# A two-layer hybrid backbone on 8 cores: the first head's gating chain in two token units, its value units in four PSUM banks and among the last projection tiles

## The chip, the cores and the metric

One Trainium2 chip, 8 NeuronCores. Each core runs the same program on one element of the batch; the cores exchange nothing. The metric is the device time of one execution in microseconds, that of the slowest core. A core has TensorE (PE, its weight loads are listed as PEld), VectorE (DVE), ScalarE (ACT), GpSimd (POOL), which here also starts the weight loads, and SyncE (SP), which starts the other loads and the stores. Every engine runs its own instruction list in order, and the lists are tied to each other by semaphores.

## The reference

A core holds 256 context tokens and 2048 latent tokens of width 1024 (2304 tokens in all). Layer 0 is a gated linear recurrence with 16 heads, run in both directions:

```
q, v, zf, zb, g = split(h @ w_in, 5)
q = silu(q)
f = lb + (1 - lb) * sigmoid(z)          # for zf and zb
logf = log(f);  k = 1 - f
# chunk by chunk, per head and direction:
b = cumsum(logf)
o = (q * exp(b)) @ S + masked(q exp(b) . k exp(-b)) @ v
S = exp(b_last) * S + (k * exp(b_last - b)).T @ v
y = (rms(o_f + o_b) * silu(g)) @ w_out;  x = x + gate * y
```

Layer 1 is a second recurrence (RG-LRU) with a short convolution; the change does not touch it.

## The kernel before, in words

Tokens lie along the free dimension in 18 tiles of 128. The stages follow each other: a prologue (modulation rows, normalisation, transposing the normalised tokens into `hT0`), the 16 heads of layer 0, a middle stage with the output projection of layer 0, and layer 1.

**Projections of a head.** Four quantities (q, the two gate inputs, the output gate) times five token blocks (`TBS`: 512, 512, 512, 512, 256 tokens) make 20 projection tiles, numbered t = 0 to 19, of 8 matmuls each (`pe_proj`, line 717). They alternate between PSUM banks 0 and 1, so tile k waits until tile k-2 has been evicted by ACT (`act_evict`: silu at lines 1123 and 1127, tanh at line 1132). For head 0 the tiles 0 to 11 run between the last transposes of the prologue (`pe_norm`, line 587; copied out by ACT at line 1045), and tiles 12 to 19 open `pe_heads`.

**The gating chain of a head.** It works on two token units (`TU`): unit 0 has token tiles 0 to 7 (projection tiles 0 to 7 feed it), unit 1 has tiles 8 to 17 (projection tiles 8 to 19). For each unit: ACT takes the logarithm (`act_ln`, line 1153), DVE makes four cumulative sums (`dve_scan`, lines 1539, 1541, 1528, 1530) and four small end values (`dve_ends`, lines 1551 to 1554), ACT makes four exponentials (`act_exp`, lines 1159 to 1163), DVE makes four products for Q and four for K (`dve_QK`: `dve_Q` line 1575, `dve_K` line 1584). After both units, POOL and ACT make the rates (`pool_rates`, `act_rates` line 1170).

**Value units.** A pair of heads shares values, made in 9 units of two token tiles: 16 matmuls into PSUM bank 2 (`pe_v`, line 732), then one DVE copy into `vT` (`dve_v`, line 1508). Unit k waits for the copy of unit k-1 (`v_v`), as there is one bank.

**The loop.** `pe_heads`, `act_heads`, `dve_heads` and `pool_heads` run over s = -1 to 15. Step s holds the projections and gating chain of head s+1 and the scores, states and output of head s. In steps s >= 0 the chain of head s+1 is spread over the projections: `act_ln` of unit 0 behind tile 7, `act_exp` of unit 0 behind tile 12. In step s = -1 (head 0, nothing to attend to yet) the order is written out apart:

- PE: tiles 12 to 19, then value units 0 to 8, then tile 0 of head 1.
- ACT: evictions of tiles 12 to 19, `act_ln` of units 0 and 1, `act_exp` of units 0 and 1, `act_rates`, then the evictions of head 1.
- DVE: scan and ends of unit 0, the same of unit 1, value copies 0 to 8, Q and K of unit 0, Q and K of unit 1.
- POOL: the load of head 1's projection weights (`load_wq`, line 459) once all 20 tiles of head 0 are done, `pool_rates`, the load of the next value weights (`load_wv`, line 464) once all 9 value units are done.

**Waits that matter here.** The eviction of head 1's tile 0 waits for the Q products of unit 0 (`v_Q` >= 4, as it overwrites `qs`), those of tiles 1 and 2 for the K products (`v_K` >= 4); PE's tile 2 of head 1 waits for the first of these evictions. The first key transposes of head 0 (`pe_kt`, line 747) wait for all K products, the first scores (`pe_scores`, lines 785 to 790, banks 6 and 7) for all Q and K products. State matmuls use banks 4 and 5, the transposes of the prologue used banks 4 to 7.

Of the kernel before, what the change touches and what calls it, by code (L numbers as in the profile page):

```python
# [62 lines left out]
def build_nc():  # L63
# [23 lines left out]
    with contextlib.ExitStack() as st:  # L87
# [18 lines left out]
        pb = [ps_all[:, i * 512:(i + 1) * 512] for i in range(8)]  # L106
# [600 lines left out]
        def pe_proj(e, h, bi, i):  # L707
# [10 lines left out]
                              start=(kc == 0), stop=(kc == 7))  # L718
            mm.then_inc(p_pj, 1)

        def pe_v(e, g, u, wm):
            k = 9 * g + u
            if u == 0:
                e.wait_ge(ld_wv, 16 * (g + 1))
            if k > 0:
                e.wait_ge(v_v, k)
            if wm > 0:
                e.wait_ge(v_wm, wm)
            for cc in range(2):
                n = 2 * u + cc  # L730
                for kc in range(8):
                    mm = e.matmul(pb[2][:, cc * 256:(cc + 1) * 256], lhsT=hT0[:, kc, n * 128:(n + 1) * 128], rhs=wv[:, kc, :],  # L732
                                  start=(kc == 0), stop=(kc == 7))
            mm.then_inc(p_v, 1)

# [32 lines left out]
        def pe_scores(e, h, q):  # L768
            blk, c2_ = SCU[q]
            bk = pb[6 + q % 2]  # L770
            if q == 0:
                e.wait_ge(v_Q, 8 * h + 8)
                e.wait_ge(v_K, 8 * h + 8)
            if q < 2:
                if h > 0:
                    e.wait_ge(v_ro, 5 * (h - 1) + 1 + q)
                    if q == 0:
                        e.wait_ge(a_rl, 5 * h)
            else:
                e.wait_ge(v_P, 9 * h + q - 1)  # L780
            Q, K = QQ[h % 2], KK[h % 2]
            n0 = TBS[blk][0] // 128 + c2_
            for cc in range(2):
                t0, o0 = (n0 + cc) * 128, cc * 256
                e.matmul(bk[:, o0 + 64:o0 + 128], lhsT=K[:, 0, t0:t0 + 128], rhs=Q[:, 0, t0 + 64:t0 + 128], start=True, stop=True)
                e.matmul(bk[:, o0 + 128:o0 + 192], lhsT=K[:, 1, t0:t0 + 128], rhs=Q[:, 1, t0:t0 + 64], start=True, stop=True)
            for cc in range(2):
                t0, o0 = (n0 + cc) * 128, cc * 256
                e.matmul(bk[0:64, o0:o0 + 64], lhsT=K[:, 0, t0:t0 + 64], rhs=Q[:, 0, t0:t0 + 64], start=True, stop=True)
                mm = e.matmul(bk[64:128, o0 + 192:o0 + 256], lhsT=K[:, 1, t0 + 64:t0 + 128], rhs=Q[:, 1, t0 + 64:t0 + 128],  # L790
                              start=True, stop=True)
            mm.then_inc(p_sc, 1)
# [55 lines left out]
        def pe_heads(e):  # L848
            for s in range(-1, NH):
                hp, ha = s + 1, s  # L850
                vu = v_units(s)
                for t in range(20):
                    if hp < NH and (hp > 0 or t >= 12):
                        pe_proj(e, hp, t // 4, t % 4)
                    if ha < 0:
                        continue
                    if t in KT_AT:
                        u = KT_AT.index(t)
                        pe_kt(e, ha, u)
                        for q in SCB[u]:  # L860
                            pe_scores(e, ha, q)
                    if t in M_AT:
                        m = 2 * M_AT.index(t)
                        pe_M(e, ha, m)
                        pe_M(e, ha, m + 1)
                    if t == 9:
                        pe_vu(e, s, vu, 0)
                    if t == 14:
                        pe_vu(e, s, vu, 1)
                    if t == 17 and ha < 8:  # L870
                        pe_wm(e, ha)
                    if t % 4 == 3 and t >= 7 and ha == NH - 1:
                        pe_rows(e, t // 4 - 1)
                if ha < 0:
                    for g, u in vu:
                        pe_v(e, g, u, 0)
                    continue
                pe_M(e, ha, 8)
                pe_vu(e, s, vu, 2)
                pe_out_block(e, ha, 0)  # L880
                pe_out_block(e, ha, 1)
                pe_out_block(e, ha, 2)
                pe_ss(e, ha, 0)
                pe_out_block(e, ha, 3)
                pe_ss(e, ha, 1)
                pe_out_block(e, ha, 4)
                pe_vu(e, s, vu, 3)
                pe_ss(e, ha, 2)
                pe_ss(e, ha, 3)
                pe_vu(e, s, vu, 4)  # L890
                pe_ss(e, ha, 4)
# [252 lines left out]
        def act_ln(e, h, u):  # L1144
            e.wait_ge(a_ev, 20 * h + (8 if u == 0 else 20))
            if 0 < h < 9 and u == 1:
                e.wait_ge(st_wm, 16 * h)
                e.wait_ge(p_wm, h)
            if h == 0 and u == 0:
                e.wait_ge(n_hb, 18)  # L1150
            if h > 0:
                e.wait_ge(v_Q, 8 * h - 4 + 4 * u)
            e.activation(out=lu[u], in_=su[u], func=AF.Ln, scale=c1v[:, h:h + 1], bias=c0v[:, h:h + 1]).then_inc(a_ln, 1)  # L1153

        def act_exp(e, h, u):
            e.wait_ge(v_scan, 8 * h + 4 * u + 4)
            e.wait_ge(v_ex, 8 * h + 4 * u + 4)
            w = TU[u][1] * 128
            e.activation(out=lu[u][:, 0:w], in_=du[u][:, 0:w], func=AF.Exp).then_inc(a_E, 1)  # L1159
            e.activation(out=lu[u][:, w:2 * w], in_=du[u][:, w:2 * w], func=AF.Exp, scale=-1.0).then_inc(a_E, 1)  # L1160
            e.wait_ge(a_E, 8 * h + 4 * u + 2)
            e.activation(out=du[u][:, 0:w], in_=du[u][:, 0:w], func=AF.Exp, scale=-1.0).then_inc(a_E, 1)
            e.activation(out=du[u][:, w:2 * w], in_=du[u][:, w:2 * w], func=AF.Exp).then_inc(a_E, 1)
# [34 lines left out]
        def act_heads(e):  # L1198
            for s in range(-1, NH):
                hp, ha = s + 1, s  # L1200
                for t in range(20):
                    if hp < NH and (hp > 0 or t >= 12):
                        act_evict(e, hp, t // 4, t % 4)
                    if ha < 0:
                        continue
                    if t == 7 and hp < NH:
                        act_ln(e, hp, 0)
                    if t == 12 and hp < NH:
                        act_exp(e, hp, 0)
                    if t in KT_AT:  # L1210
                        act_kt(e, ha, KT_AT.index(t))
                    if t % 4 == 3 and t >= 7 and ha == NH - 1:
                        act_rows(e, t // 4 - 1)
                if ha < 0:
                    act_ln(e, hp, 0)
                    act_ln(e, hp, 1)
                    act_exp(e, hp, 0)
                    act_exp(e, hp, 1)
                    act_rates(e, hp)
                    continue  # L1220
                if hp < NH:
                    act_ln(e, hp, 1)
                act_sq(e, ha, 0)
                act_sq(e, ha, 1)
                act_rstd(e, ha, 0)
                act_sq(e, ha, 2)
                act_rstd(e, ha, 1)
                act_sq(e, ha, 3)
                act_rstd(e, ha, 2)
                act_sq(e, ha, 4)  # L1230
                if hp < NH:
                    act_exp(e, hp, 1)
                act_rstd(e, ha, 3)
                act_rstd(e, ha, 4)
                if hp < NH:
                    act_rates(e, hp)
# [266 lines left out]
        def dve_v(e, g, u):  # L1503
            k = 9 * g + u
            e.wait_ge(p_v, k + 1)
            if g >= 2:
                e.wait_ge(p_o, 5 * (2 * g - 2))
            e.tensor_copy(out=vT[g % 2][:, 2 * u:2 * u + 2, :], in_=pb[2].rearrange("p (c v) -> p c v", v=256)).then_inc(v_v, 1)  # L1508

        def dve_mask(e, h, bi):  # L1510
            for q in SCB[bi]:
# [6 lines left out]
        def dve_scan(e, h, u):  # L1518
            dve_scan_half(e, h, u, 0)
            dve_scan_half(e, h, u, 1)  # L1520
# [35 lines left out]
        def dve_QK(e, h, u):  # L1556
            dve_Q(e, h, u)
            dve_K(e, h, u)
# [39 lines left out]
        def dve_heads(e):  # L1598
            for s in range(-1, NH):
                hp, ha = s + 1, s  # L1600
                vu = v_units(s)
                if ha < 0:
                    dve_scan(e, hp, 0)
                    dve_ends(e, hp, 0)
                    dve_scan(e, hp, 1)
                    dve_ends(e, hp, 1)
                    for g, u in vu:
                        dve_v(e, g, u)
                    dve_QK(e, hp, 0)
                    dve_QK(e, hp, 1)  # L1610
                    continue
                dve_mask(e, ha, 0)
# [214 lines left out]
```

## Time and profile before

| | us |
|---|---|
| median of 3 runs | 2216.06 |
| lowest, highest | 2086.45, 2220.74 |
| the profiled execution | 2075.58 |
| its span on the slowest core (core 6) | 2074.0 |
| span on the other cores | 2063.9 to 2073.5 |
| busy PE / DVE / ACT / POOL | 1640.6 / 1517.8 / 1371.4 / 390.1 |
| mean granted TensorE clock, slowest core | 0.907 |

The profile shows one execution, on its slowest core; start times are microseconds from the span's start. A row of the timeline has start, duration, engine, line and operation, output and input, the count of merged instructions, and in brackets the idle time of the engine before it with what ended it. A row of the chain of waits has start, duration, engine and line.

### The profile page before, as it was taken

To read this page: it belongs to the slowest core of one execution; us is meant where nothing else is said; L and a number is where in the kernel's file an instruction comes from. 1 tells how busy PE (TensorE), PEld (TensorE's weight loads), DVE (VectorE), ACT (ScalarE), POOL (GpSimd) and SP (SyncE) were. 2 spreads that over 40 slices of the span, in tenths; PEclk is the share of its full clock that TensorE was granted. 3 is DMA by queue.
4 is the path that set the end of the run, shared out by engine and by line. 5 is a ranking of instruction groups with operands and counts; after the bars stand their busy time and mean duration, and the time that the engine had idled before them with its cause. 6 is when DMAs were issued, how large, how long until landed. Compare 5 with 4: busy or idle time off the path is not lost.

```text
span 2074.0 us, 34675 instructions; the slowest of 8 cores (2063.9 to 2074.0 us)
## 1 busy us (share of the span) xinstructions
PE 1640.6 (79%) x10341; PEld 870.7 (42%) x10496; DVE 1517.8 (73%) x1958; ACT 1371.4 (66%) x1727; POOL 390.1 (19%) x732
## 2 busy tenths in 40 slices
PE   2768888988889888889883879977868777776787
PEld 0335555645555455555542434432323232222333
DVE  2837677676786777777766346638999999998787
ACT  2745667666676677676664223349999999998822
POOL 1002122221222122222122200002232332313000
PEclk9789999999999999999996589988988989898889
DMA  9311331223412122221115066521323132314437
GB/s 191 106 21 32 58 69 32 43 53 59 68 32 47 29 38 49 38 42 21 25 38 88 2 147 201 187 26 18 44 31 51 21 51 31 46 21 131 113 93 217
DMA packets 121701, 135.42 MB, mean 65 GB/s; under 512 B 98064, under 2 KB 98192, under 8 KB 117418
## 3 DMA queue, kind: packets, MB, share of 16 engines
q0 software_dynamic: 42208, 54.53, 17.5%
q1 hardware_dynamic: 76240, 70.28, 11.8%
q10 hardware_dynamic: 3072, 8.39, 1.3%
q8 instruction: 90, 1.47, 0.3%
q14 instruction: 91, 0.75, 0.1%
HBM read 155.82 MB, written 36.08 MB: 93 GB/s over the span
## 4 chain that ended last, share of the span: by engine, by line
PE 38%; issue 22%; DVE 18%; ACT 17%; DMA 2%; POOLq 2%; DVEq 1%; POOL 1%; ACTq 0%; SPq 0%
PE ps L717 17%; PE ps L615 6%; PE ps L634 5%; DVE arena L1740 3%; ACT arena L1153 2%; ACT L1123 2%; ACT arena L1322 2%; DVE arena L1575 2%; DVE arena L1662 2%; POOLq L434 2%; ACT arena L1325 2%; PE ps L696 1%; ACT arena L1159 1%; DVE arena L1541 1%; DVE arena L1584 1%
## 5 line engine op out<-in xcount | busy, mean ns | idle before, releaser
L717 PE MATMUL ps<-arena 128*128 128x512 bf16 (+1 forms) x2488 | 540.8, 369 | 60.2 <-ACT arena L1123 50.3
L717 PEld LDWEIGHTS ps<-arena 128*128 128x128 bf16 x2560 | 244.7, 100 | 306.4 <-issue 100.8
L482 POOL TENSOR_SCALAR arena<-arena,small 128x128 bf16<-128x128 f32 x544 | 191.7, 377 | 601.1 <-DVE arena L1500 349.7
L972 PE MATMUL ps<-arena 128*128 128x512 bf16 (+1 forms) x628 | 174.2, 395 | 57.4 <-ACT arena L1284 51.7
L913 PE MATMUL ps<-arena 128*128 128x512 bf16 (+1 forms) x630 | 154.8, 411 | 69.7 <-DVE arena L1667 65.8
L1132 ACT ACTIVATE arena<-ps 128x512 f32<-128x512 f32 (+1 forms) x160 | 86.7, 551 | 167.7 <-PE ps L717 167.2
L1284 ACT ACTIVATE arena<-ps,rgvh 128x512 f32<-128x512 f32 (+1 forms) x320 | 180.1, 654 | 10.5 <-PE ps L972 6.7
L1500 DVE SCALAR_TENSOR_TENSOR arena<-arena,small,ps 128x128 f32<-128x128 f32 x512 | 144.5, 341 | 52.0 <-PE ps L764 48.5
L732 PE MATMUL ps<-arena 128*128 128x256 bf16 x1152 | 144.4, 281 | 37.7 <-DVE arena L1508 37.6
L1516 DVE TENSOR_TENSOR arena<-ps,mask 128x512 bf16<-128x512 f32 x144 | 93.2, 683 | 103.4 <-PE ps L790 103.3
L615 PE MATMUL ps<-arena 128*128 128x512 bf16 x562 | 128.5, 385 | 11.1 <-DMA arena<-o 9.8
L732 PEld LDWEIGHTS ps<-arena 128*128 128x128 bf16 x1152 | 111.7, 100 | 60.6 <-issue 41.4
L913 PEld LDWEIGHTS ps<-arena 128*128 128x128 bf16 x640 | 68.3, 108 | 157.4 <-issue 112.4
L514 POOL TENSOR_TENSOR arena<-arena 128x2048 f32<-128x2048 f32 x14 | 63.4, 4531 | 364.5 <-DVE arena L1716 364.5
L949 PE MATMUL ps<-arena 128*128 128x512 bf16 x498 | 116.3, 385 | 18.7 <-ACT arena L1299 17.7
L972 PEld LDWEIGHTS ps<-arena 128*128 128x128 bf16 x640 | 53.0, 103 | 178.0 <-issue 169.2
L634 PE MATMUL ps<-arena 128*128 128x512 bf16 x502 | 115.0, 386 | 9.6 <-DVE arena L1468 6.9
L1662 DVE SCALAR_TENSOR_TENSOR arena<-ps,rgv,arena 128x2047 f32<-128x2047 f32 (+1 forms) x42 | 98.1, 2335 | 17.6 <-ACT arena L1243 17.6
L1740 DVE SCALAR_TENSOR_TENSOR arena<-arena 128x2304 f32<-128x2304 f32 x32 | 81.7, 2555 | 34.3 <-ACT arena L1325 34.3
L1734 DVE SCALAR_TENSOR_TENSOR arena<-arena 128x2304 f32<-128x2304 f32 x32 | 95.3, 3013 | 6.9 <-ACT arena L1284 6.9
L1539 DVE TENSOR_TENSOR_SCAN arena<-mk,arena 128x512 f32<-128x512 bf16 (+1 forms) x32 | 43.4, 1358 | 73.1 <-ACT arena L1153 73.1
L1575 DVE SCALAR_TENSOR_TENSOR arena<-arena,small 128x512 bf16<-128x512 f32 (+1 forms) x128 | 95.9, 810 | 0.0
(179 smaller groups left out, 3236.5 us busy)
## 6 DMA issues: line engine op xcount, KB each, us to landing
arena<-hgw POOLq DMA_DIRECT2D x16, 1024.0 KB, 9.9
arena<-adaw POOLq DMA_DIRECT2D x12, 1024.0 KB, 10.2
arena<-x SPq DMA_DIRECT2D x4, 2048.0 KB, 36.3
arena<-rgw POOLq DMA_DIRECT2D x32, 256.0 KB, 6.9
arena<-x SPq DMA_DIRECT2D x16, 512.0 KB, 5.4
x<-arena SPq DMA_DIRECT2D x16, 512.0 KB, 3.0
arena<-x SPq DMA_DIRECT2D x64, 128.0 KB, 3.9
out<-arena ACTq DMA_DIRECT2D x64, 128.0 KB, 2.9
```

The source lines that it names most:

```text
L482: e.tensor_scalar(out=Sbf[di][:, n, :], in0=Tst[di][(j - 1) % 4], scalar1=RV[d][:, n:n + 1], scalar2=1.0, op0=ALU.mult, op1=ALU.mult).then ...
L615: mm = e.matmul(pb[MB[k % 4]], lhsT=lhs, rhs=wo0[:, ec, half * 512:(half + 1) * 512], start=(ec == 0), stop=(ec == 15))
L634: mm = e.matmul(bk, lhsT=lhs, rhs=wo1[:, ec, half * 512:(half + 1) * 512], start=(ec == ecs[0] and ec in (0, 14)), stop=(ec == ecs[-1] and ...
L717: mm = e.matmul(pb[k % 2][:, 0:sz], lhsT=wq[:, kc, i * 128:(i + 1) * 128], rhs=hT0[:, kc, s0:s0 + sz], start=(kc == 0), stop=(kc == 7))
L732: mm = e.matmul(pb[2][:, cc * 256:(cc + 1) * 256], lhsT=hT0[:, kc, n * 128:(n + 1) * 128], rhs=wv[:, kc, :], start=(kc == 0), stop=(kc == 7))
L913: mm = e.matmul(XL[:, s0:s0 + sz], lhsT=wx[c % 2][:, kc, :], rhs=hT1[:, kc, s0:s0 + sz], start=(kc == 0), stop=(kc == 7))
L972: mm = e.matmul(PU[u % 3][:, 0:sz], lhsT=axb[hh % 2][:, (axi * 2 + d) * 2 + ic, ao * 128:(ao + 1) * 128], rhs=xcb[hh % 2][:, ic, s0:s0 + s ...
L1284: e.activation(out=dst[:, s0:s0 + sz], in_=PU[u % 3][:, 0:sz], func=AF.Tanh, bias=rgvh[:, c, 2 * axi + d:2 * axi + d + 1], scale=0.5).then ...
L1500: e.scalar_tensor_tensor(out=t, in0=Tst[di][(j - 1) % 4], scalar=RV[d][:, n:n + 1], in1=src, op0=ALU.mult, op1=ALU.add).then_inc(v_T, 1)
L1575: e.scalar_tensor_tensor(out=Q[:, half], in0=q4[:, half], scalar=nc1v[:, h:h + 1], in1=e1[:, g], op0=ALU.mult, op1=ALU.mult).then_inc(v_Q, 1)
L1662: mm = e.scalar_tensor_tensor(out=xc[:, 256 + lo:NT + hi], in0=XL[:, 256 + lo + sh:NT + hi + sh], scalar=cw, in1=xc[:, 256 + lo:NT + hi], ...
L1740: e.scalar_tensor_tensor(out=RT[i % 2], in0=RA[i % 3], scalar=1.0, in1=RT[i % 2], op0=ALU.add, op1=ALU.mult).then_inc(r_v, 1)
```

## The change

Only step s = -1 of the head loops and the value units of heads 0 and 1 (k < 9) change.

- The nine first value units go round the four banks 2, 4, 5, 6. Unit k waits for the copy of unit k-4 rather than k-1. Units 1 to 8 also wait until ACT has copied all 18 transposes (`n_ev` >= 18), and the first scores wait for all nine copies (`v_v` >= 9).
- PE issues value units 0 to 3 behind projection tiles 13, 15, 17 and 18, and units 4 to 8 behind tile 19.
- ACT takes the logarithm of unit 0 behind the eviction of tile 12 and the exponentials of unit 0 behind that of tile 16; logarithm and exponentials of unit 1 follow tile 19.
- DVE: scan and ends of unit 0, copies 0 and 1, Q and K of unit 0, copies 2 to 5, scan and ends of unit 1, copies 6 to 8, Q and K of unit 1.

```diff
+        def v_bank(k):
+            return pb[(2, 4, 5, 6)[k % 4]] if k < 9 else pb[2]
+
         def pe_v(e, g, u, wm):
             k = 9 * g + u
             if u == 0:
                 e.wait_ge(ld_wv, 16 * (g + 1))
-            if k > 0:
-                e.wait_ge(v_v, k)
+            if k > 3:
+                e.wait_ge(v_v, k if k >= 9 else k - 3)
             if wm > 0:
                 e.wait_ge(v_wm, wm)
+            if 0 < k < 9:
+                e.wait_ge(n_ev, 18)
...
-                    mm = e.matmul(pb[2][:, cc * 256:(cc + 1) * 256], lhsT=hT0[:, kc, n * 128:(n + 1) * 128], rhs=wv[:, kc, :],
+                    mm = e.matmul(v_bank(k)[:, cc * 256:(cc + 1) * 256], lhsT=hT0[:, kc, n * 128:(n + 1) * 128], rhs=wv[:, kc, :],
...
             if q == 0:
+                e.wait_ge(v_v, 9)
                 e.wait_ge(v_Q, 8 * h + 8)
...
                     if ha < 0:
+                        if t in (13, 15, 17, 18):
+                            pe_v(e, 0, (13, 15, 17, 18).index(t), 0)
                         continue
...
                 if ha < 0:
-                    for g, u in vu:
-                        pe_v(e, g, u, 0)
+                    for u in range(4, 9):
+                        pe_v(e, 0, u, 0)
                     continue
...
                     if ha < 0:
+                        if t == 12:
+                            act_ln(e, 0, 0)
+                        if t == 16:
+                            act_exp(e, 0, 0)
                         continue
...
                 if ha < 0:
-                    act_ln(e, hp, 0)
                     act_ln(e, hp, 1)
-                    act_exp(e, hp, 0)
                     act_exp(e, hp, 1)
                     act_rates(e, hp)
...
                 if ha < 0:
                     dve_scan(e, hp, 0)
                     dve_ends(e, hp, 0)
+                    dve_v(e, 0, 0)
+                    dve_v(e, 0, 1)
+                    dve_QK(e, hp, 0)
+                    for u in range(2, 6):
+                        dve_v(e, 0, u)
                     dve_scan(e, hp, 1)
                     dve_ends(e, hp, 1)
-                    for g, u in vu:
-                        dve_v(e, g, u)
-                    dve_QK(e, hp, 0)
+                    for u in range(6, 9):
+                        dve_v(e, 0, u)
                     dve_QK(e, hp, 1)
```

## Rows read from the trace of the kernel before

**Rows 1.** Spans and granted clocks of the cores: slowest and fastest core

```profile
core 6: 2074.0 us, clock 0.907
core 7: 2063.9 us, clock 0.907
```

**Rows 2.** Chain of waits, first 350 us: start, duration, engine and line

```profile
160.37 2.08 DVE arena L1575 x3
...
163.82 0.61 ACT arena L1123
...
229.23 0.61 ACT arena L1123
...
294.58 0.61 ACT arena L1123
```

**Rows 3.** Timeline of ACT, step s = -1

```profile
108.94 0.60 ACT L1123 ACTIVATE arena<-ps 128x512 f32<-128x512 f32 x1 [1.13 <-PE ps L717]
110.67 0.60 ACT L1132 ACTIVATE arena<-ps 128x512 f32<-128x512 f32 x1 [1.13 <-PE ps L717]
...
118.02 0.39 ACT L1127 ACTIVATE arena<-ps 128x256 bf16<-128x256 f32 x1 [0.77 <-PE ps L717]
118.42 1.28 ACT L1153 ACT_TABLE_LOAD   x1
119.72 4.51 ACT L1153 ACTIVATE arena<-arena,small 128x2048 f32<-128x2048 f32 x2
127.10 1.06 ACT L1159 ACTIVATE arena<-arena 128x1024 f32<-128x1024 f32 x1 [2.87 <-DVE small L1554]
...
130.16 1.04 ACT L1163 ACTIVATE arena<-arena 128x1024 f32<-128x1024 f32 x1
133.17 1.27 ACT L1159 ACTIVATE arena<-arena 128x1280 f32<-128x1280 f32 x1 [1.97 <-DVE small L1554]
...
138.03 0.22 ACT L1170 ACTIVATE small<-small 128x36 f32<-128x36 f32 x1
```

**Rows 4.** Timeline of DVE, step s = -1

```profile
121.91 1.23 DVE L1539 TENSOR_TENSOR_SCAN arena<-mk,arena 128x512 f32<-128x512 bf16 x1 [17.38 <-ACT arena L1153]
...
126.91 1.49 DVE L1539 TENSOR_TENSOR_SCAN arena<-mk,arena 128x640 f32<-128x640 bf16 x1
...
132.99 0.68 DVE L1508 CAST arena<-ps 128x512 bf16<-128x512 f32 x1
...
159.72 2.73 DVE L1575 SCALAR_TENSOR_TENSOR arena<-arena,small 128x512 bf16<-128x512 f32 x4
162.36 2.49 DVE L1584 SCALAR_TENSOR_TENSOR arena<-arena 128x512 bf16<-128x512 f32 x4
```

**Rows 5.** Timeline of PE, the value units of step s = -1

```profile
117.48 1.91 PE L732 MATMUL ps<-arena 128*128 128x256 bf16 x16
133.82 3.57 PE L732 MATMUL ps<-arena 128*128 128x256 bf16 x16 [14.43 <-DVE arena L1508]
...
157.09 1.91 PE L732 MATMUL ps<-arena 128*128 128x256 bf16 x16 [0.94 <-DVE arena L1508]
```

**Rows 6.** Timeline of ACT, step s = 0: logarithm of unit 0 between evictions

```profile
177.16 1.28 ACT L1153 ACT_TABLE_LOAD   x1
...
180.57 1.28 ACT L1123 ACT_TABLE_LOAD   x1
181.86 0.60 ACT L1123 ACTIVATE arena<-ps 128x512 f32<-128x512 f32 x1
```

**Rows 7.** Head 1's weight load: POOL's issue, then landing times over 16 heads

```profile
118.19 0.53 POOL L459 DMA_DIRECT2D arena<-hgw  x1 [77.84 <-PE ps L717]
...
DMA to landing us min/median/max: 8.1/9.9/14.0
```

**Rows 8.** Stretches about one head step long: busy times, granted clock, DMA

```profile
426.00:491.00 65.00, 56.04 (x464) 35.33 (x471) 47.98 (x93) 43.72 (x58) 14.21 (x40) 0.99 0.26 47
491.00:557.00 66.00, 56.57 (x444) 34.17 (x449) 47.60 (x92) 43.42 (x57) 15.34 (x42) 0.94 0.32 54
```

More of the change, by code:

```diff
@@ L1507, in dve_v @@
                 e.wait_ge(p_o, 5 * (2 * g - 2))
-            e.tensor_copy(out=vT[g % 2][:, 2 * u:2 * u + 2, :], in_=pb[2].rearrange("p (c v) -> p c v", v=256)).then_inc(v_v, 1)
+            e.tensor_copy(out=vT[g % 2][:, 2 * u:2 * u + 2, :], in_=v_bank(k).rearrange("p (c v) -> p c v", v=256)).then_inc(v_v, 1)
         def dve_mask(e, h, bi):
```

## The prediction, made before the changed kernel ran

> **What bounds the kernel now.** I read the spans of the cores first [rows 1]: core 6 ends last, 10.1 us behind core 7 at the same mean clock, so a change of a few microseconds is within what cores of one execution differ by. Then the chain of waits [rows 2]. The reader is to see in it that the Q products of unit 0 (160.37) release the first eviction of head 1 at 163.82, and that nothing else stands between; the timelines below show what the Q products waited for. From there the loop is regular: the same eviction comes at 163.82, 229.23 and 294.58, 65.41 and 65.35 us apart. Whatever brings the one at 163.82 forward should bring all later work forward by as much, since every load and store behind it is started by a semaphore of that work.
>
> In the timelines of the three engines [rows 3 to 5] the waste shows. PE does value unit 0 at 117.48, right behind tile 19, then is idle for 14.43 us, because DVE's copy 0 stands behind both scans; the copy begins at 132.99. Then PE and DVE alternate in one bank for eight units, 133.82 to 159.0: 1.91 us of matmuls and 0.94 idle while DVE copies, 2.85 a unit [rows 5]. Two of the eight units took 3.57 rather than 1.91 us: after the long idle time PE ran them at the lower level (1.2 GHz), the later ones at 2.4. Q of unit 0 could have begun at 129 (its exponentials were done) and began at 159.72 [rows 4].
>
> **The change, worked out as a schedule.** I replay the new order with the old durations, starting at 108.94, when ACT evicts tile 12 [rows 3]. Nothing ahead of this moves.
>
> Prices. A 512-token tile on PE is 1.73 us (evictions at 108.94 and 110.67 are PE-paced), a 256-token tile half of it, 0.87; a value unit at 2.4 GHz 1.75 when back to back (its row's 1.91 has the pipeline's drain in it) [rows 3, 5]. An eviction is 0.60 or 0.38. A function-table load is 1.28 us with 0.02 before the next instruction [rows 3, 6]. Both logarithms together are 4.51, and DVE follows that of unit 0 at 121.91, so unit 0 is 2.1 and unit 1 about 2.4. Scans and ends: unit 0 from 121.91 to 126.95 is 5.0, unit 1 from 126.91 to 132.99 is 6.1 [rows 4]. Exponentials: 127.10 to 131.20 is 4.1 for unit 0, 133.17 to 138.03 is 4.9 for unit 1. Q and K of unit 0 are 2.65 and 2.4. A copy is 0.6.
>
> - ACT: tile 12 evicted 109.5; table, logarithm 0, table back: 1.30 + 2.11 + 1.29 = 4.7, the same piece that step s = 0 shows as 177.16 to 181.86 [rows 6]. Tile 13 is evicted at 114.2 to 114.8, tile 14 until 115.4.
> - PE meanwhile: tile 13 to 110.6, value unit 0 to 112.3, tile 14 to 114.1; tile 15 waits for the eviction of 13 and runs 115.0 to 116.8, unit 1 to 118.5, tile 16 to 119.4, tile 17 to 120.3, unit 2 to 122.0, tile 18 to 122.9, unit 3 to 124.7.
> - ACT evicts 15 (117.5) and 16 (119.9), then table, exponentials 0, table: 1.30 + 4.1 + 1.29, to 126.7. DVE's scan 0 ended at 113.1 + 5.0 = 118.1, so these exponentials wait for nothing. Evictions of 17 and 18 until 127.5; PE's tile 19 waited 2.4 us for that of 17 and ends at 128.1; eviction of 19 until 128.6.
> - ACT: table (129.9), logarithm 1 (132.4). DVE: copies 0 and 1, Q of unit 0 from 123.4, K until 128.6, copies 2 and 3 until 129.8, copies 4 and 5 as PE delivers units 4 (129.9) and 5 (131.7), until 132.4. So scan 1 begins at 132.5; both of its conditions come together.
> - Scan and ends 1 until 138.6; exponentials 1 until 143.7; rates 0.22; table 1.28; the first eviction of head 1 at 145.1, against 163.82. Its own condition, the Q products of unit 0, is met since 126.1.
>
> The shift is 163.8 - 145.1 = **18.7 us**. In other words the last eviction of head 0 ends 10.2 us later (128.6 instead of 118.4), because ACT now does unit 0's part ahead of it, and what follows it shrinks from 163.8 - 118.4 = 45.4 to 145.1 - 128.6 = 16.5 us, by 28.9.
>
> What is late next? PE ends value unit 8 at about 137 and must then have head 1's weights. POOL starts that load when tile 19 is done: at 118.19 before, about 128.7 now, and it lands 8.1 to 14.0 us later [rows 7], at 136.8 to 142.7. Tiles 0 and 1 of head 1 need 3.5 us, so in the worst case PE has them at 146.2 and the shift loses 1.1 us. The other load of POOL's queue, the next value weights, moves from after unit 8 at 159 to after unit 8 at 137 and is not wanted before the middle of step 0. Q and K of unit 1 follow the copies 6 to 8 and the exponentials and end at 147.5; the first key transposes come 7.6 us behind the first eviction, at 152.7, and the scores after them, so their new wait for nine copies (met at 140.5) costs nothing. The wait for all 18 transposes' copies (met before 107) costs nothing either. Unit 5 of the values uses the bank of unit 1, copied long before; the waits for copies k-4 of units 6 to 8 are met in time. SP has no part in this step.
>
> The Trainium skill, in "ScalarE: Activation LUTs", section "What ACT_TABLE_LOAD costs", speaks against this edit: it puts a switch at 1.28 us for the load and about 1.38 more for a drain, 2.66 in all. By it the four added switches would cost 5.5 us more than in my sum, and the shift would be near 13 us. The load's own time agrees with the row; the 0.02 us behind it shows no drain.
>
> **The sum.** 2075.58 (profiled execution: span 2074.0 and 1.6 around it) - 18.7 = 2056.9. The median of the runs shown, 2216.06, lies 6.8% above that execution, the lowest run, 2086.45, 0.5%. My number is made against the profiled execution; against the lowest run the same shift would read 2068.
>
> **Rivals.**
> - *A. As worked out*, shift 15 to 20 us: 2055 to 2061, best 2057. The regular distance of the steps and prices taken from the same step speak for it. Chance 0.66.
> - *B. PE at the lower level in the new gaps.* DVE's scan 1 now stands behind copies 4 and 5. PE is idle 2.4 us ahead of tile 19; if its clock falls there, tile 19 and units 4 and 5 take 0.87 + 3.3 us more (1.91 to 3.57 each [rows 5]), scan 1 starts 4 us later, and the shift is 14 to 15; a fall also at head 1's first tiles makes it 11: 2061 to 2065. Against it: PE fell after 14.43 us of idle time and not in the 0.94 us gaps; 2.4 lies between, nearer the short ones. The bound, lower level over all of PE's work from 110 on (19 us of it, doubled), would eat the whole 18.7. Chance 0.14.
> - *C. A table switch between evictions stalls for more than its row.* In the sum each of four added switches is 1.30 us; an unseen cost as long as the load again makes 5.1 us more, shift 13.6, 2062. Against it: step 0 goes through the same piece at 4.70 us without a hole [rows 6]. Chance 0.04 (this is what the page's rule would do).
> - *D. The gain is given back later, no difference.* Head 1 begins with something unfinished, such as K products of unit 1 or the weights. It would need 18 us of lateness; the K products end 5 us ahead of need and the weights at worst 1.1 us behind. A late wait elsewhere in step 0 is possible: 2070 to 2078. Chance 0.09.
> - *E. Slower: the denser start lets the granted clock fall in the regular steps.* It decides from 18.7 / 15 = 1.25 us per head step on. Twice that gives 2075.58 + 18.7 = 2094. Against it: stretches of 65 and 66 us with 0.99 and 0.94 of the full clock hold the same PE busy time (56.0 and 56.6 us) [rows 8], so 0.05 of clock is worth about 1 us a step, and the change leaves those steps as they are. Chance 0.05. The remaining 0.02 is for a larger gain than 22 us.
>
> **How the numbers follow.** Predicted is A, 2057. The range for 8 in 10 takes A, B, C and the low part of D, and the difference of the profiled execution to the lowest run at its upper end: 2046 to 2076; at the low end stands half of what the cores of one execution differ by. A 2% change, about what a measurement of this kernel can tell from none, is 41 us. No case but an extreme E or an unknown one reaches it: faster 0.02, same 0.95, slower 0.03.
>
> **What would show it.** In the changed profile: the first eviction of head 1 near 145 (right if 143 to 149), and the next at 65.4 us distance; no PE idle time above 3.5 us between 105 and 145; 16 matmuls of value units at 1.91 us, not 3.57; table loads of 1.28 before the logarithms and exponentials of unit 0 with ACT's piece at 4.7 us; tile 17's eviction near 126.8; scan 1 at 132.5; the weight load issued near 128.7. I am wrong if scan 1 waits for copy 5 by several microseconds (B), if the piece on ACT is longer than 4.7 (C), if the eviction is early but the next ones drift back (D), or if step lengths grow above 66.6 us (E).

## The result and the profile after

The changed kernel took 2065.12 us (median of 9 runs, 2058.25 to 2068.77), the kernel before 2082.56 us beside it. The ratio of the two is 0.9916 with a 95% interval of 0.9896 to 0.9937: 17.5 us faster (0.0084 of 2082.56), within 13 and 22. By the 2% bound that is the same speed; the interval still excludes no change. Forecast were 18.7 us. Executions in which the cores of one die ran at a lower granted clock and took longer are left out of every ratio here, and the set of e9 below had no others.

The profiled execution's spans and clocks, slowest and fastest core, against [rows 1]:

```profile
core 5: 2063.6 us, clock 0.908
core 6: 2047.1 us, clock 0.911
```

The slowest core is now core 5, and it reaches tile 12's eviction at 110.91, 1.97 us later than core 6 did before [rows 3]. So absolute times of the two pages don't compare; I count from tile 12's eviction on the same core. ACT's timeline of core 5 (lines have moved: 1153 is 1161, 1159 to 1163 are 1167 to 1171, the evictions 1123, 1132, 1127 are 1131, 1140, 1135):

```profile
110.91 0.60 ACT L1131 ACTIVATE arena<-ps 128x512 f32<-128x512 f32 x1 [1.13 <-PE ps L717]
111.53 1.28 ACT L1161 ACT_TABLE_LOAD   x1
112.82 2.10 ACT L1161 ACTIVATE arena<-arena,small 128x2048 f32<-128x2048 f32 x1
114.94 1.28 ACT L1140 ACT_TABLE_LOAD   x1
116.23 1.09 ACT L1140 ACTIVATE arena<-ps 128x512 f32<-128x512 f32 x2
...
121.98 1.28 ACT L1167 ACT_TABLE_LOAD   x1
123.28 1.06 ACT L1167 ACTIVATE arena<-arena 128x1024 f32<-128x1024 f32 x1
...
127.29 0.64 ACT L1140 ACTIVATE arena<-ps 128x256 f32<-128x256 f32 x2
128.91 1.28 ACT L1135 ACT_TABLE_LOAD   x1 [0.99 <-PE ps L717]
130.20 0.39 ACT L1135 ACTIVATE arena<-ps 128x256 bf16<-128x256 f32 x1
130.66 1.28 ACT L1161 ACT_TABLE_LOAD   x1
131.96 2.52 ACT L1161 ACTIVATE arena<-arena,small 128x2560 f32<-128x2560 f32 x1
141.21 1.27 ACT L1167 ACTIVATE arena<-arena 128x1280 f32<-128x1280 f32 x1 [6.73 <-DVE small L1564]
...
146.31 1.28 ACT L1131 ACT_TABLE_LOAD   x1
147.60 0.60 ACT L1131 ACTIVATE arena<-ps 128x512 f32<-128x512 f32 x1
```

The first eviction of head 1 comes at 147.60, 36.69 us behind tile 12's; before it was 163.82 - 108.94 = 54.88 on core 6. I call this distance the stretch. From 111.53 to the eviction at 116.23 the interleaved logarithm is what [rows 6] showed: load, 2.1 us, load, eviction, 4.70 from the first load to the eviction. One thing stands out: behind the exponentials (123.28) the tanh evictions of tiles 17 and 18 follow at 127.29 without a load, and the load stands in front of tile 19's silu at 128.91.

PE in the same execution (value units are line 737):

```profile
128.66 8.90 PE L737 MATMUL ps<-arena 128*128 128x256 bf16 x80
138.73 3.61 PE L717 MATMUL ps<-arena 128*128 128x512 bf16 x16 [1.17 <-DMA arena<-hgw]
148.34 9.17 PE L717 MATMUL ps<-arena 128*128 128x512 bf16 x32 [6.00 <-ACT arena L1131]
157.35 0.61 PE L752 MATMUL ps<-ident,arena 128*128 128x128 bf16 x8
```

Five units run back to back in 8.90 us, where one took 2.85 with its wait before. But tiles 0 and 1 of head 1 end at 142.34, PE then has nothing to do for 6.00 us, and the four tiles behind the gap take 9.17 us, at a granted clock of 0.76 (148.34 to 157.35). In the kernel before, the same 32 matmuls stood behind 2.10 us without work. Here are core 6 and then core 4 of that trace:

```profile
164.56 7.07 PE L717 MATMUL ps<-arena 128*128 128x512 bf16 x32 [2.10 <-ACT arena L1123]
```

```profile
164.56 8.75 PE L717 MATMUL ps<-arena 128*128 128x512 bf16 x32 [2.10 <-ACT arena L1123]
```

Five cores were like core 6, at the full 2.4 GHz. Cores 0, 4 and 5 lost 1.7 us there already (granted clock 0.80 on core 4 from 164.50 to 173.20). The key transposes (line 752) now follow the first eviction by 157.35 - 147.60 = 9.75 us, against 7.64 for core 6 before and 9.33 for cores 0, 4 and 5.

I read the same three distances from the timelines of all eight cores; the table has medians over the cores, in us, with the lowest and highest core in brackets. The last distance runs from head 1's first eviction to head 2's, and is step 0.

| kernel, first profile | stretch | first eviction to key transposes | step 0 | stretch + step 0 |
|---|---|---|---|---|
| before | 54.04 (53.16 to 56.54) | 7.65 (7.64 to 9.33) | 65.45 (63.78 to 67.17) | 119.5 |
| changed | 36.67 (36.67 to 36.69) | 9.78 (9.02 to 10.47) | 67.12 (66.47 to 67.80) | 103.8 |

So the change wins 17.4 us in the stretch and loses 1.7 in step 0, 15.7 us together. The remaining 1.8 us to the 17.5 of the runs is less than the trace of one execution can tell (below).

### The profile page after: what moved, and what is told of

It is laid out like the page before. It is cut to its first block, busy times and chain, and to the rows that moved or that the text cites. A ratio compares the mean times of both kernels' runs of the same rounds, so it can differ in the third digit from the quotient of the medians.

```text
span 2063.6 us, 34855 instructions; the slowest of 8 cores (2047.1 to 2063.6 us)
## 1 busy us (share of the span) xinstructions
PE 1668.0 (81%) x10496; PEld 871.7 (42%) x10496; DVE 1518.1 (74%) x1958; ACT 1378.5 (67%) x1731; POOL 388.9 (19%) x732
## 4 chain that ended last, share of the span: by engine, by line
PE 44%; ACT 19%; issue 17%; DVE 14%; DMA 2%; POOLq 1%; DVEq 0%; POOL 0%; ACTq 0%; SPq 0%
PE ps L717 18%; PE ps L615 6%; PE ps L634 5%; PE ps L921 4%; PE ps L980 2%; PE ps L957 2%; ACT arena L1294 2%; DVE arena L1754 2%; ACT arena L1161 2%; ACT L1131 2%; DVE arena L1585 2%; POOLq L434 1%; ACT arena L1167 1%; PE ps L696 1%; ACT arena L1168 1%
## 5 line engine op out<-in xcount | busy, mean ns | idle before, releaser
L717 PE MATMUL ps<-arena 128*128 128x512 bf16 (+1 forms) x2560 | 558.3, 371 | 51.6 <-ACT arena L1131 45.6
L980 PE MATMUL ps<-arena 128*128 128x512 bf16 (+1 forms) x640 | 176.2, 394 | 56.5 <-ACT arena L1294 52.0
L921 PE MATMUL ps<-arena 128*128 128x512 bf16 (+1 forms) x640 | 155.2, 410 | 61.5 <-DVE arena L1681 58.5
L957 PE MATMUL ps<-arena 128*128 128x512 bf16 x512 | 123.1, 397 | 27.1 <-ACT arena L1309 26.9
L615 PE MATMUL ps<-arena 128*128 128x512 bf16 x576 | 129.8, 385 | 7.8 <-DMA arena<-o 7.8
L737 PEld LDWEIGHTS ps<-arena 128*128 128x128 bf16 x1152 | 111.5, 99 | 36.4 <-issue 17.5
L634 PE MATMUL ps<-arena 128*128 128x512 bf16 x512 | 116.4, 388 | 8.5 <-DVE arena L1478 6.9
L1135 ACT ACTIVATE arena<-ps 128x512 bf16<-128x512 f32 (+1 forms) x80 | 44.4, 556 | 72.2 <-PE ps L717 72.0
```

The source lines that it names most:

```text
L615: mm = e.matmul(pb[MB[k % 4]], lhsT=lhs, rhs=wo0[:, ec, half * 512:(half + 1) * 512], start=(ec == 0), stop=(ec == 15))
L634: mm = e.matmul(bk, lhsT=lhs, rhs=wo1[:, ec, half * 512:(half + 1) * 512], start=(ec == ecs[0] and ec in (0, 14)), stop=(ec == ecs[-1] and ...
L717: mm = e.matmul(pb[k % 2][:, 0:sz], lhsT=wq[:, kc, i * 128:(i + 1) * 128], rhs=hT0[:, kc, s0:s0 + sz], start=(kc == 0), stop=(kc == 7))
L737: mm = e.matmul(v_bank(k)[:, cc * 256:(cc + 1) * 256], lhsT=hT0[:, kc, n * 128:(n + 1) * 128], rhs=wv[:, kc, :], start=(kc == 0), stop=(kc ...
L921: mm = e.matmul(XL[:, s0:s0 + sz], lhsT=wx[c % 2][:, kc, :], rhs=hT1[:, kc, s0:s0 + sz], start=(kc == 0), stop=(kc == 7))
L957: mm = e.matmul(PU[u % 3], lhsT=wg[c % 2][:, kc, :], rhs=hT1[:, kc, 256 + s0:256 + s0 + sz], start=(kc == 0), stop=(kc == 7))
```

## The experiments

Stretches and ratios of all are gathered in a table at the end of this section.

**e1_banks_only.** The kernel before, with the edits of `v_bank`, `pe_v`'s waits and `pe_scores`' wait alone:

```diff
-            if k > 0:
-                e.wait_ge(v_v, k)
+            if k > 3:
+                e.wait_ge(v_v, k if k >= 9 else k - 3)
+            if 0 < k < 9:
+                e.wait_ge(n_ev, 18)
...
-in_=pb[2].rearrange("p (c v) -> p c v", v=256)
+in_=v_bank(k).rearrange("p (c v) -> p c v", v=256)
```

> The kernel before with the four banks alone (units 0 to 8 still behind tile 19, ACT's and DVE's order as before). Theory (either half of the change would bring most of the gain, since both shorten the same stretch from tile 12's eviction to the first eviction of head 1, 54.0 us before and 36.7 changed, medians over cores): units 0 to 3 run at once, units 4 to 8 are paced by PE (1.75 us) behind both scans, the stretch becomes 39 us, or 42 if PE restarts at the lower clock level after some 9 us of idle time; time 10 to 14 us below before. Rival (the four banks are worth nothing while DVE's copies stand behind both scans, the gain is all in the gating chain's order): stretch 52 to 54, time within 2 us of before.

The stretch was 40.74 us and the ratio to before 0.9929 (0.9911 to 0.9948). PE in its timeline:

```profile
121.89 7.15 PE L737 MATMUL ps<-arena 128*128 128x256 bf16 x64
138.34 10.25 PE L737 MATMUL ps<-arena 128*128 128x256 bf16 x80 [9.29 <-DVE arena L1514]
```

Units 0 to 3 run at once, unit 4 waits 9.29 us for the first copy behind both scans, and the last five pass in 10.25 us. So the four banks alone bring 13.3 of the stretch's 17.4 us; the rival, that they are worth nothing while the copies stand behind the scans, fell.

**e2_one_bank.** The changed order with one bank:

```diff
-            return pb[(2, 4, 5, 6)[k % 4]] if k < 9 else pb[2]
+            return pb[2]
...
-            if k > 3:
-                e.wait_ge(v_v, k if k >= 9 else k - 3)
+            if k > 0:
+                e.wait_ge(v_v, k)
```

> The changed kernel with the value units back in one bank, each waiting for the copy of the one ahead; order of all engines as changed. Theory: unit 3 waits for copy 2, which stands behind Q and K of unit 0 on DVE, and tile 19 is queued behind unit 3 on PE; the stretch grows from 36.7 to about 43.5, time about 7 us above the changed kernel and 10 below before. Rival (units under the tiles are hidden whatever their bank): stretch 36.7 to 38, time within 1.5 us of the changed kernel.

The ratio to before is 0.9986 (0.9968 to 1.0004), about 3 us, with an interval from 7 us to none, and the stretch 50.86 instead of the 43.5 I expected. PE and then DVE of its slowest core:

```profile
127.15 1.04 PE L717 MATMUL ps<-arena 128*128 128x256 bf16 x8
134.62 3.57 PE L737 MATMUL ps<-arena 128*128 128x256 bf16 x16 [6.42 <-DVE arena L1518]
...
145.16 1.91 PE L737 MATMUL ps<-arena 128*128 128x256 bf16 x16 [1.06 <-DVE arena L1518]
152.53 3.50 PE L737 MATMUL ps<-arena 128*128 128x256 bf16 x16 [5.46 <-DVE arena L1518]
157.09 1.91 PE L737 MATMUL ps<-arena 128*128 128x256 bf16 x16 [1.06 <-DVE arena L1518]
158.83 3.62 PE L717 MATMUL ps<-arena 128*128 128x512 bf16 x16
```

```profile
149.33 1.47 DVE L1540 TENSOR_TENSOR_SCAN arena<-arena,mk 128x640 f32<-128x640 f32 x1
151.59 0.68 DVE L1518 CAST arena<-ps 128x512 bf16<-128x512 f32 x1
```

The expected wait of unit 3 for copy 2 (behind Q and K) is the 6.42. A second one I had left out: unit 7 waits 5.46 us for copy 6, which stands behind the scans of unit 1, and units 7 and 8 hold back tiles 0 and 1 of head 1 (158.83). Behind each wait the next unit took 3.5 us (3.2 to 3.6 over the cores). With one bank the new order shortens the stretch by 3 us, stretch and step 0 together by 5 to 6. With four banks it is worth the difference of e1 and the change, 4 us of stretch, and 2.4 when step 0 is counted in.

**e3_filler.** The changed kernel with matmuls in the 6.00 us gap:

```diff
                         pe_proj(e, hp, t // 4, t % 4)
+                    if hp == 1 and t == 1:
+                        for i in range(24):
+                            e.matmul(pb[7], lhsT=ident[:], rhs=hT0[:, i % 8, 0:512], start=True, stop=True)
```

> The changed kernel plus 24 matmuls of 128x512 into the unused bank 7, behind tile 1 of head 1, where PE is idle for 6.0 us; they compute nothing that is read. Theory (after this gap PE runs head 1's next tiles at the lower clock level, which puts the first key transposes 9.8 us behind the first eviction instead of 7.65 and takes back 2 of the 18.7 us that were forecast): transposes back at 7.7, step 0 back from 67.1 to 65.4 us, time about 2 us below the changed kernel. Rival (step 0 is longer for another reason, such as Q and K of unit 1 now later against head 1, or a lower clock from the denser start): transposes stay at 9.8, time the same or up to 2 us longer.

```profile
144.27 5.34 PE L863 MATMUL ps<-arena,ident 128*128 128x512 bf16 x24
150.35 7.07 PE L717 MATMUL ps<-arena 128*128 128x512 bf16 x32 [0.74 <-ACT arena L1134]
157.26 0.61 PE L752 MATMUL ps<-ident,arena 128*128 128x128 bf16 x8
```

The stretch stays at 36.67, the four tiles take 7.07 again, and the transposes are back at 7.65 us on all eight cores. The granted clock over these four tiles is 1.00, against 0.76 in the changed kernel. Nothing else was changed, so the 2.1 us behind the gap are TensorE's clock. Step 0 fell to 63.91, 3.2 us below the changed kernel and 1.5 below what I expected: a second piece of it, the modulation matmuls of line 675, takes 1.89 us on seven cores and 3.20 on core 5. In the changed kernel it took 2.9 to 3.5 us on six of the eight cores (3.08 on core 5). The kernel before had 2.75 to 3.57 on six cores too, so this piece is no loss of the change; the added matmuls win it on top. The total did not show either gain: 0.9913 (0.9878 to 0.9947).

**e4_exp_late.** The exponentials of unit 0 behind tile 19:

```diff
-                        if t == 16:
-                            act_exp(e, 0, 0)
...
                     act_ln(e, hp, 1)
+                    act_exp(e, hp, 0)
                     act_exp(e, hp, 1)
...
-                    dve_v(e, 0, 0)
-                    dve_v(e, 0, 1)
-                    dve_QK(e, hp, 0)
-                    for u in range(2, 6):
+                    for u in range(6):
                         dve_v(e, 0, u)
                     dve_scan(e, hp, 1)
                     dve_ends(e, hp, 1)
+                    dve_QK(e, hp, 0)
```

> The changed kernel with the exponentials of unit 0 taken out from behind tile 16 and put between the logarithm and the exponentials of unit 1, where ACT waits 6.7 us for DVE's second scans; DVE does copies 0 to 5, scans of unit 1, Q and K of unit 0, copies 6 to 8, Q and K of unit 1. Theory (the path now goes through ACT's exponentials of unit 0 and their table switches to tile 19): tile 19 is evicted 3 to 4 us earlier, the stretch becomes about 33.3 us, time about 3 us below the changed kernel. Rival (the path is held by DVE's copies 4 and 5 or by Q of unit 0, so the early exponentials are needed): stretch 36.7 or longer, time the same or longer.

The stretch was 33.80 on every core, 2.9 us shorter, with the four exponentials now inside ACT's wait for the second scans:

```profile
130.67 2.52 ACT L1161 ACTIVATE arena<-arena,small 128x2560 f32<-128x2560 f32 x1
133.09 1.04 ACT L1167 ACTIVATE arena<-arena 128x1024 f32<-128x1024 f32 x1
...
139.55 1.27 ACT L1167 ACTIVATE arena<-arena 128x1280 f32<-128x1280 f32 x1 [2.37 <-DVE small L1563]
```

So the exponentials behind tile 16 cost 2.9 us rather than save any: they delay tile 19, and nothing needs them that early. The time, 0.9907 (0.9883 to 0.9931), can't be told from the change's 0.9916.

**e5_exp_late_filler.** e4 with 20 matmuls in the gap, as in e3.

```diff
+                    if hp == 1 and t == 1:
+                        for i in range(20):
+                            e.matmul(pb[7], lhsT=ident[:], rhs=hT0[:, i % 8, 0:512], start=True, stop=True)
```

> Both local gains together: the exponentials of unit 0 late (stretch 33.8 us) and 20 matmuls of 128x512 into the unused bank 7 behind tile 1 of head 1 (they compute nothing that is read). If the two add, the second eviction of tile 0 (head 2) comes 33.8 + 63.9 = 97.7 us behind tile 12's, against 103.8 in the changed kernel: 6 us, and the time is 4 to 7 us below the changed kernel run beside it. If what step -1 and step 0 give is taken back in later steps, the head 2 eviction is early but the time is within 2 us of the changed kernel.

Stretch 33.80, step 0 63.86, together 97.7: as expected, the two add in the median. On core 4 tiles 0 and 1 of head 1 were late (2.22 us of wait for the weights, then 5.30 us instead of 3.61), the added matmuls then held back tile 2, and the sum is 101.9. The ratio is 0.9866 (0.9828 to 0.9903), that of the changed kernel in the same set (e8) 0.9910; the interval of e8 reaches up from 0.9879, so they overlap.

**e6_units_behind.** All nine units behind tile 19:

```diff
-                        if t in (13, 15, 17, 18):
-                            pe_v(e, 0, (13, 15, 17, 18).index(t), 0)
...
-                    for u in range(4, 9):
+                    for u in range(9):
                         pe_v(e, 0, u, 0)
...
-                    dve_v(e, 0, 0)
-                    dve_v(e, 0, 1)
                     dve_QK(e, hp, 0)
-                    for u in range(2, 6):
-                        dve_v(e, 0, u)
+                    dve_v(e, 0, 0)
+                    dve_v(e, 0, 1)
                     dve_scan(e, hp, 1)
                     dve_ends(e, hp, 1)
-                    for u in range(6, 9):
+                    for u in range(2, 9):
```

> The changed kernel with all nine value units behind tile 19 again (four banks and the gating chain's order kept; DVE: scan and ends of unit 0, Q and K of unit 0, copies 0 and 1, scan and ends of unit 1, copies 2 to 8). Theory (the place among the tiles is worth little: what counts is that copies no longer stand ahead of the chain and that banks let PE run on): stretch 38 to 39.5 us, now set by PE, PE has no gap of 6 us in front of head 1's tiles 2 and following, so the transposes come at 7.65; head 2's eviction 102 to 105 us behind tile 12's, time within 2 us of the changed kernel. Rival (units must be among the tiles, as they cost their full 14 us of PE otherwise): stretch 45 us or more, time 7 us or more above the changed kernel.

Stretch 39.36, transposes 7.65, step 0 63.80; together 103.2 against 103.4 for the changed kernel beside it, and 0.9896 (0.9853 to 0.9940) against 0.9910. Units among the tiles shorten the stretch by 2.7 us and open the gap, with which step 0 is 3.3 us longer: on balance no number here shows a worth of their place. On core 4, where PE waited 4.58 us in front of tile 19, that 256-column tile took twice its time:

```profile
127.62 1.87 PE L717 MATMUL ps<-arena 128*128 128x256 bf16 x8 [4.58 <-ACT arena L1138]
```

**e7_before_again and e8_after_again.** Both kernels unchanged.

> The kernel before once more, for a second trace: how much the time from head 2's first eviction to the end (1833 to 1845 us by core in the first trace) moves between executions of one kernel. If it moves by 5 us or more, a local gain of 3 us can't be told in the whole time.

> The changed kernel once more beside the others of this set. Stretch 36.67 us on every core, key transposes at 9.0 to 10.5, head 2's eviction 103.8 us behind tile 12's; ratio to before 0.990 to 0.994.

Before, second trace: stretch 55.71, step 0 65.44, but from head 2's first eviction to the end 1851.8 us (median over cores) against 1837.6 in the first. This part differs by 14 us between the two traces, so the end of a trace can't say whether 3 us of step 0 arrive. (The two traces belong to different sets, and whether both come from one chip is not on record.) The difference arises late. From tile 12's eviction to the first eviction of head 15, the last head, the medians over the cores are 954.0 and 954.8 us for the two traces of before, and 938.0 and 938.5 for the two of the changed kernel: 16 to 17 us less, still there 14 steps behind head 1. Changed, second trace: 36.68, 9.97, 66.72, ratio 0.9910 (0.9879 to 0.9941).

**e9_late_both and e11_late_both_again**, with the changed kernel beside each. The moves of e4 and e6 together, with no added matmuls:

```diff
                     dve_scan(e, hp, 0)
                     dve_ends(e, hp, 0)
-                    dve_v(e, 0, 0)
-                    dve_v(e, 0, 1)
-                    dve_QK(e, hp, 0)
-                    for u in range(2, 6):
+                    for u in range(2):
                         dve_v(e, 0, u)
                     dve_scan(e, hp, 1)
                     dve_ends(e, hp, 1)
+                    for u in range(2, 6):
+                        dve_v(e, 0, u)
+                    dve_QK(e, hp, 0)
```

> Four banks kept; all nine value units behind tile 19 and the exponentials of unit 0 between logarithm and exponentials of unit 1 (DVE: scan and ends of unit 0, copies 0 and 1, scan and ends of unit 1, copies 2 to 5, Q and K of unit 0, copies 6 to 8, Q and K of unit 1). No added matmuls. Theory (the path is tile 19's eviction, logarithm 1, scans 1, exponentials 1; everything not needed ahead of tile 19 belongs behind it, and nine units behind it fill PE up to head 1's tiles): tile 19 is evicted about 11.5 us behind tile 12, the stretch from tile 12's eviction to head 1's first is 29 to 31 us (36.67 changed), transposes 7.65 to 9 behind that, head 2's eviction 93.5 to 97 us behind tile 12's (103.6 changed); time 7 to 10 us below the changed kernel beside it. Rival (PE now sets the path: tiles, nine units and two tiles of head 1 in a row, with waits for copies 2 to 4 behind scans 1): stretch 34 us or more, time within 3 us of the changed kernel.

> The changed kernel beside the other of this set: stretch 36.67 us, head 2's eviction 103.4 to 103.8 us behind tile 12's, ratio to before 0.990 to 0.994.

The set of e9 gave no ratio. Its trace gives the stretch, 31.98, and step 0, 64.61 (63.8 on cores 0 to 3). So it was run again.

> The kernel of e9_late_both once more, since its time was set there by the cores of one die with a lower granted clock. Theory (the local gain reaches the end as that of the change does): stretch 31.6 to 33.6 us, head 2's eviction 95.4 to 99 us behind tile 12's, time 6 to 9 us below the changed kernel beside it. Rival (gains of step -1 beyond the change's are taken back by the later clock): time within 3 us of the changed kernel.

> The changed kernel beside the one above: stretch 36.67 us, head 2's eviction 103.4 to 104.1 us behind tile 12's, ratio to before 0.990 to 0.994.

Stretch 33.17 (31.61 to 33.47), transposes 7.64 on all cores, step 0 63.80, together 97.0. Ratio to before 0.9887 (0.9868 to 0.9907); the changed kernel beside it 0.9925 (0.9908 to 0.9942). PE and ACT of its slowest core:

```profile
136.60 5.65 PE L737 MATMUL ps<-arena 128*128 128x256 bf16 x48 [0.33 <-DVE arena L1515]
142.09 3.62 PE L717 MATMUL ps<-arena 128*128 128x512 bf16 x16
146.15 7.07 PE L717 MATMUL ps<-arena 128*128 128x512 bf16 x32 [0.45 <-ACT arena L1129]
```

PE now goes from the units into head 1 with gaps of 0.33 and 0.45 us, and paces the stretch itself. What is left of its clock lies earlier, behind a wait for tile 13's eviction, which ACT's logarithm holds back:

```profile
118.04 7.06 PE L717 MATMUL ps<-arena 128*128 128x512 bf16 x40 [2.70 <-ACT arena L1138]
```

On six cores these tiles 15 to 19 took 7.05 to 7.17 us, on cores 2 and 7 5.50, and just those two have the short stretches, 31.61 and 31.99. The gap was 2.70 us on all.

The two intervals just fail to touch: in this set the version is about 8 us (0.0038 of 2086.58) below the changed kernel. That rests on three executions of it and four of the changed one, whose ratio is the highest of its four sets; against the other three (0.9910 to 0.9916) the intervals overlap. By the sums it is 6.8 us. It has the smallest sum of all, and needs no matmuls that compute nothing.

All kernels, distances in us (medians over the cores, for e12 over cores 4 to 7), sorted by the sum:

| kernel | stretch | transposes | step 0 | sum | ratio to before |
|---|---|---|---|---|---|
| before; e7 | 54.04; 55.71 | 7.65; 7.64 | 65.45; 65.44 | 119.5; 121.2 | 1 |
| e2, one bank | 50.86 | 7.65 | 63.81 | 114.7 | 0.9986 |
| e1, banks alone | 40.74 | 8.49 | 65.50 | 106.2 | 0.9929 |
| changed; e8; e10; e12 | 36.67; 36.68; 36.68; 36.68 | 9.78; 9.97; 9.55; 10.15 | 67.12; 66.72; 67.38; 66.46 | 103.8; 103.4; 104.1; 103.1 | 0.9916; 0.9910; 0.9914; 0.9925 |
| e6, units behind | 39.36 | 7.65 | 63.80 | 103.2 | 0.9896 |
| e3, filler | 36.67 | 7.65 | 63.91 | 100.6 | 0.9913 |
| e4, exponentials late | 33.80 | 9.19 | 66.84 | 100.6 | 0.9907 |
| e5, both | 33.80 | 7.65 | 63.86 | 97.7 | 0.9866 |
| e11, both moves | 33.17 | 7.64 | 63.80 | 97.0 | 0.9887 |

The sum of before is about 120.3 (mean of the two traces). A kernel whose sum is 16.5 us less should have the ratio 1 - 16.5/2084 = 0.992, and four sets measured 0.991 to 0.9925 for the changed one. One with 23 us less should have 0.989; e11 has 0.9887. What step -1 and step 0 win arrives at the end, within the intervals.

## Why the prediction was right, and where it was off

**The stretch.** Worked out were 145.1 - 108.94 = 36.16 us; all cores have 36.67. Nearly every station was met when core 5's 1.97 us are taken off: tile 13's eviction 114.26 (114.2), exponentials 0 at 121.31 (121.2), logarithm 1 at 129.99 (129.9), scan 1 at 132.61 (132.5), exponentials 1 at 139.24 (138.6), the first eviction of head 1 at 145.63 (145.1). The missing 0.5 us is DVE's wait of 0.47 between the last scan and the ends of unit 1. (The end of the exponentials 1 stood at 143.7 in the sum; 138.6 and its own 4.9 give 143.5.)

**Before's side of the difference.** I took 54.88 from core 6. On the eight cores it is 53.16 to 56.54, in steps of about 1.65 us: a value unit is 3.57 or 1.91 us, by whether TensorE still runs at 1.2 GHz, and cores have different numbers of the former. The median gives 17.4 us for the shift rather than 18.7.

**"PE at the lower level in the new gaps" (rival B).** Half of it came true, at the place that B named second. In front of tile 19 the gap was 1.07 us, not 2.4, and nothing fell. In front of tile 2 of head 1 it was 6.00 us. My own schedule had it there (tiles 0 and 1 done by about 142, eviction at 145.1), but I priced only the weights' arrival and wrote that no gap above 3.5 us would be seen. This step failed: the four tiles took 9.17 instead of 7.07 us, and step 0 is 1.7 us longer. e3 shows the cause. The argument against B was weak too: it set 14.43 us of idle time against 0.94 and put 2.4 nearer the short ones, from core 6 alone. Cores 0, 4 and 5 of the same trace had lost 1.7 us behind 2.10 us of idle time, at this very place. That 2.4 us would have cost nothing was not shown.

**Table loads.** Four were forecast, and ACT has four instructions more (1731 against 1727). The Trainium skill's rule of 2.66 us a switch, in "ScalarE: Activation LUTs", section "What ACT_TABLE_LOAD costs", would have made the stretch about 42 us (an estimate from its 1.38 us drain, four times). The trace does not agree: the stretch is 36.67, with 1.28 us loads and the next instruction 0.01 to 0.02 behind. I had put one of the four in the wrong place: between the exponentials and tile 17's tanh there is none, and it stands in front of tile 19's silu instead. The Trainium skill lists exp and tanh in one set ("ScalarE: Activation LUTs", section "Table sets: the hidden batching unit"). The trace agrees: 127.29 follows the exponentials without a load. Tile 17 was therefore evicted at 125.3, 1.4 us before my 126.7, and the load cost the same 1.3 us two tiles later, so the sum did not change.

**What is late next.** The weights: issued at 129.37, used at 138.73, PE idle for 1.17 us, inside my 8.1 to 14.0. The new waits of scores and units cost nothing, as said.

**Given back later (D), slower by the clock (E).** Neither. The table shows the sums arriving in the ratios, and 16 to 17 us are still there at head 15. Step 0 is the exception: its 67.1 us lie above the 66.6 that the prediction named as the sign of E, by the 1.7 us that the gap costs. The 14 steps from head 1 to head 15 together took 901.3 us (median over the cores) against 900.0 before, step 0's 1.7 included, so the later ones are no longer than they were. The part behind head 2's first eviction differs by 14 us between the two traces of the kernel before, so the end of a single trace would not have told.

**The time.** 2057 was forecast from 2075.58, the runs have 2065.12. The shift was right to 1.2 us (18.7 against 17.5), and that closeness is in part luck: the traces give 15.7, as 0.8 us of the 18.7 were core 6's own, 0.5 DVE's wait, and 1.7 the gap; the interval, 13 to 22, holds both. The other 7 us are that the profiled execution was among the fastest of before's runs, whose median with the later runs is 2082.56. So 2065.12 lies outside A's own 2055 to 2061, at the upper end of B's, though the mechanism is A's.

## What to carry to other kernels

When a unit of work ping-pongs between two engines through one bank, price the bank before the order: here four banks alone gave three quarters of the gain, and the reordering alone about 3 us in the time, not clear of none, since every copy that stands behind a long chain blocks the producer and what is queued behind it. Ahead of the tile that everything waits for, put only what is needed there; the exponentials and value units moved in front of tile 19 were better off behind it, in waits that existed anyway. And when a chain gets shorter, look for the gap that opens on the engine beside it: a few microseconds without matmuls made the next ones slower, and it takes all eight cores to see it, as the slowest one may be spared.

## What the runs showed of the hardware that I had not expected

- TensorE's clock after gaps. After 6.00 us without matmuls 32 matmuls of 512 columns took 9.17 us (granted clock 0.76), with 24 matmuls in the gap 7.07 (1.00). After 4.58 us a 256-column tile took 1.87 us, against 0.87 to 1.04; after 6.42 and 5.46 us a value unit took 3.57 and 3.50, against 1.91. After gaps of 1.07 and 0.96 us nothing was slower. In between the length alone did not decide: the same 32 matmuls behind 2.10 us took 8.75 us on three cores of before and on four of e1, and 7.07 on the others; behind 2.70 us six cores of e11 were slower and two not.
- A change of ScalarE's functions from exp to tanh needed no table load, from ln to tanh and from exp to silu it did.
- Two traces of one kernel, perhaps not from one chip, differ by 14 us in 1840 behind the same point, at mean granted clocks of about 0.908 and 0.899 (medians over the cores).
